# Eight-core encoder block: replicated parameters as single rows spread by TensorE, six constants made from the identity

## The chip, the cores and the metric

One Trainium2 chip, eight cores, one program. Each core computes 32 of the 256 tokens, with no traffic between cores. The metric is the device time of the slowest core in microseconds (us), from the start of the program to its end. PE is the matrix engine, DVE the vector engine, ACT the scalar engine, POOL the GpSimd engine and SP the engine that issues most DMAs; "partition" is one of the 128 rows of on-chip memory.

## What is computed

The reference is one layer of an encoder over 16 meta tokens and 256 tokens of width 2048, in float32:

```python
xn   = rms_norm(h, norm1_g)
proj = xn @ w_in                      # q, k, v of two attentions, two gates
lam  = exp(sum(lambda_q1*lambda_k1)) - exp(sum(lambda_q2*lambda_k2)) + 0.2
# differential attention: 8 heads, q and k normed per head with gains,
# softmax(s - slope*|distance|), p[0] - lam*p[1], output normed with a gain, times 0.8
# neighbourhood attention: 16 heads, window 8 x 16 on the token grid, bias table rpb
h    = h + (sig(g_da)*branch_da(o_da) + sig(g_na)*branch_na(o_na)) @ w_out
x2   = rms_norm(h, norm2_g)
# PEER: x2 @ w_query, top 16 of 128 twice, top 16 of the 256 sums, softmax,
# out = sum over 8 heads x 16 experts of g * gelu(x2 . u[e]) * v[e]
h    = h + peer(x2)
```

## The kernel before

All weights come as 128 chunks of 1 MB (128 partitions of 8192 bytes) in the order that PE uses them, into a ring of 8 slots (`w_slot`). SP issues them in one loop (L301 to L314): chunk n waits until chunk n - 8 has been used (`chunk_used`), and is then queued on the one DMA queue of SP, behind everything that was queued earlier. The order of the chunks (`chunk_order`) is eight groups "k, q, q" (chunks 0 to 23), eight groups "gate_da, gate_da, v" (24 to 47), then gate_na and kv_na (48 to 79), branch_da and branch_na, out, and query. After that POOL gathers 32 tiles of expert rows of 2 MB each with indirect DMAs on its own queue (L388, L394), and the gathers start while the last query chunks still arrive.

In the k, v and kv_na chunks float32 products are done in three parts: ACT rounds a half chunk to a short format (`w_hi`, L430, `cut_high`), DVE takes the rest (`w_lo`, L643, `cut_low`), and PE multiplies (L987, L992, `three_products`). ACT and DVE walk through a list of 64 such cuts, and every other piece of their work is written out by hand between calls `cut_high(n)` and `cut_low(n)`. Each engine runs its own list in order, so an instruction that waits holds everything behind it on its engine.

The start, in the order of SP: `gain1`, a quarter of the tokens (`hid`), chunk 0, three quarters of `hid`, chunk 1, then ten constants (L311, list `CONSTS`), chunks 2 to 5, eight parameters (L314, list `PARAMS`), chunk 6 and so on. The constants are full tiles of 128 partitions: the identity `ident` (64 KB), `same_token` (64 KB), `pick`, `iota`, `own_block`, `own_pair`, `own_half` (1 to 8 KB each), `distance` (136 KB, into `alibi[:, 3, :]`), `slope` (2 KB) and `mask` (56 KB). The parameters are `q_gain` and `k_gain` (32 KB each), `o_gain` (64 KB), `lambdas` (128 KB), `gain2` (256 KB), `h_own` (256 KB), `rpb` (224 KB) and `subk` (128 KB). Of these, the host has repeated `q_gain`, `k_gain`, `o_gain`, `lambdas` and `gain2` over the partitions, and `distance` and `mask` over four groups of 32 partitions.

Who uses them: PE multiplies the sums of squares by `same_token` in the second k group (L1055), DVE picks the diagonals (L666), which give `rstd`. DVE makes `qk_gain`, `o_gain`, `neg_lam` and `pv_sign` after the fourth k group's cuts are queued (L673 to L683), with one exponential on ACT (L449). POOL adds `mask` to `rpb` (L340), makes four `alibi` tiles (L346), and later the selectors from `same_token`. At the first v chunk ACT and DVE first cut the chunk and then copy the finished k products out of PSUM (L457, L458, L689), and PE starts the v products only when they are out (`k_out`), since both use the PSUM tile `kv`. `gain2` is used once, after the out chunks (L820).

Of the kernel before, what the change touches and what calls it, by code (L numbers as in the profile page):

```python
# [32 lines left out]
P = 128  # L33
# [24 lines left out]
RING = 8  # L58
# [3 lines left out]
Z_RING = 4  # L62
WAVES = 2
# [39 lines left out]
lam_dots lam_exp lam_done lam_col qk_gain_half qk_gain_ready og_ready rows_zeroed qz_zeroed  # L103
k_out q_out k_sq_ready q_sq_ready k_var q_var k_ln q_ln k_rstd q_rstd k_normed q_scaled q_normed qz_ready kt_ready
s_max s_neg p_exp p_inv p_coef p_normed pt_ready v_out
pv_da_done o_da_sq o_da_var o_da_ln o_da_rstd o_da_scaled o_da_out
kv_na_out kn_sq_ready kn_var kn_ln kn_rstd kn_normed kt_na_ready
rpb_ready alibi_ready last_rows_ready sn_ready sn_max sn_neg pn_exp pn_inv pn_normed pt_na_ready pv_na_done o_na_out o_turned
gate1_exp gate1_den gate1_ready gate2_exp gate2_den gate2_ready
m_half m_other m_ready m_turned h2_ready x2g_ready x2_turned ss2_ready ss2_done ln2_ready rstd2_ready  # L110
q2_ready q2_turned x2_ready x_hi_ready x_rest_ready x_lo_ready x_lo2_ready xp_pool xp_ready sel_ready
s_sb_ready top_step best_step decode_step best_shift routed e_ready e_spread idx_ready
g_exp g_sum_ready g_inv_ready g_ready g_wide_ready g_spread z_zeroed
bx_ready dot_done gelu_ready z_ready uv_used peer_done out_ready stored""".split()


def block_kernel(nc, a, out):

    ctx = ExitStack()
    with ctx:  # L120
# [90 lines left out]
        q_gain, k_gain, qk_gain = (place(n, [P, DH]) for n in ("q_gain", "k_gain", "qk_gain"))  # L211
        o_gain = place("o_gain", [P, P])
        lam_v, lam_w = place("lam_v", [P, 4, DH]), place("lam_w", [P, 2, DH])
        gain2, h_own = place("gain2", [P, GC]), place("h_own", [P, GC])
# [3 lines left out]
        lam_e, neg_lam, pv_sign = place("lam_e", [P, 2]), place("neg_lam", [P, 1]), place("pv_sign", [P, 1])  # L218
# [10 lines left out]
        s_max, s_neg, s_sum, s_inv = (place(n, [P, 4]) for n in ("s_max", "s_neg", "s_sum", "s_inv"))  # L229
        at_pt = cursor[0]  # L230
        pt = place("pt", [P, 4, 3, P])
        at_o = cursor[0]
# [28 lines left out]
        gain1_in, const_in, param_in = sem("gain1_in"), sem("const_in"), sem("param_in")  # L261
# [4 lines left out]
        CONSTS = ((ident, "ident"), (same_token, "same_token"), (pick, "pick"), (iota, "iota"),  # L266
                  (own_block, "own_block"), (own_pair, "own_pair"), (own_half, "own_half"),
                  (alibi[:, 3, :], "distance"), (slope, "slope"), (mask, "mask"))
        PARAMS = ((q_gain, "q_gain"), (k_gain, "k_gain"), (o_gain, "o_gain"), (lam_v, "lambdas"), (gain2, "gain2"),
                  (h_own, "h_own"), (rpb, "rpb"), (subk, "subk"))  # L270
# [25 lines left out]
        def _(sp):  # L296
# [4 lines left out]
            for n in range(N_CHUNKS):  # L301
                if n >= RING:

                    sp.wait_ge(chunk_used, n - RING + 1)
                sp.dma_start(w_slot[n % RING][:], a["weights"][n]).then_inc(landed[n % RING], 16)
                if n == 0:
                    for m in range(1, 4):
                        load_hid(m)
                if n == 1:
                    for tile, name in CONSTS:  # L310
                        sp.dma_start(tile[:], a[name]).then_inc(const_in, 16)  # L311
                if n == 5:
                    for tile, name in PARAMS:
                        sp.dma_start(tile[:], a[name]).then_inc(param_in, 16)  # L314
# [6 lines left out]
        def _(pool):  # L321
# [16 lines left out]
            pool.wait_ge(const_in, ALL_CONSTS)  # L338
            pool.wait_ge(ev["rows_zeroed"], 1)
# [12 lines left out]
            pool.wait_ge(ev["z_zeroed"], 1)  # L352
            for n, dst in enumerate((sel_low, sel_high)):
# [50 lines left out]
        def _(act):  # L404
# [45 lines left out]
            cut_high(FIRST_CUT["v"] - 10)  # L450
# [180 lines left out]
        def _(dve):  # L631
            dve.memset(eps[:], EPS).then_inc(ev["consts_set"], 1)
            dve.memset(ones[:], 1.0).then_inc(ev["consts_set"], 1)
            cuts = [0]
# [65 lines left out]
            dve.wait_ge(ev["qk_gain_ready"], 1)  # L700
# [38 lines left out]
            dve.wait_ge(ev["lam_col"], 1)  # L739
# [36 lines left out]
            dve.wait_ge(ev["og_ready"], 1)  # L776
# [43 lines left out]
            dve.tensor_tensor(x2g[:], h2[:], gain2[:], ALU.mult).then_inc(ev["x2g_ready"], 1)  # L820
# [8 lines left out]
            dve.tensor_tensor(x_cut[2][:], x_rest[:], x_cut[1][:].bitcast(F32), ALU.subtract).then_inc(ev["x_lo2_ready"], 1)  # L829

# [588 lines left out]
```

## Time and profile before

| what | us |
|---|---|
| median of 3 runs | 631.09 |
| lowest and highest of them | 624.91, 631.9 |
| the profiled execution | 629.71 |
| its span, slowest core (core 1) | 627.9 |
| spans of the eight cores | 625.6 to 627.9 |
| PE busy in the span | 460.9 (73%) |
| DMA moved | 205.72 MB, mean 328 GB/s |

The span runs from the first to the last instruction of a core; 1.8 us of the execution's own time lie around it. "DMA share" is the mean busy share of the core's 16 DMA engines; where it is 1.00, the stream of data is the limit, and where it is below while PE is busy all the time, PE is.

### The profile page before, as it was taken

What the parts mean: (1) busy time and instruction counts of PE and PEld (TensorE: products, weight loads), DVE (VectorE), ACT (ScalarE), POOL (GpSimd) and SP (SyncE); (2) the same over time, 40 slices, a digit from 0 to 9 for tenths busy, and PEclk for the clock granted to TensorE, in tenths of its full rate; (3) what the DMA queues carried; (4) which work ended last, traced back from release to release, by engine and by line L of the source; (5) the groups of instructions that cost most, each with busy time, mean ns of one, the idle gap of its engine ahead of it and who ended that gap; (6) DMA issues with size and microseconds to landing.
All of it is one profiled execution on the core that took longest, in us unless ns stands there. A gap on an engine that the chain in (4) does not pass through costs nothing.

```text
span 627.9 us, 6003 instructions; the slowest of 8 cores (625.6 to 627.9 us)
## 1 busy us (share of the span) xinstructions
PE 460.9 (73%) x2418; PEld 206.3 (33%) x2418; DVE 219.7 (35%) x371; ACT 130.2 (21%) x222; POOL 56.6 (9%) x70
## 2 busy tenths in 40 slices
PE   1879984999999989875656565654777666665755
PEld 1445651656555646531001002222221212121211
DVE  3512232623245766522000002140963434343334
ACT  4312122332135445420000003001311101010101
POOL 1330000000000040000000003020121111111110
PEclk9889997888888888867556656575575656567566
DMA  8999999999999999999999999999999999999994
GB/s 232 313 334 340 326 345 342 341 336 311 296 289 293 333 333 340 343 347 339 335 334 348 341 346 339 333 343 344 343 336 347 343 340 340 340 340 345 338 336 160
DMA packets 26812, 205.72 MB, mean 328 GB/s; under 512 B 4256, under 2 KB 5152, under 8 KB 6048
## 3 DMA queue, kind: packets, MB, share of 16 engines
q1 hardware_dynamic: 21888, 138.23, 66.0%
q0 software_dynamic: 4896, 67.11, 31.1%
q8 instruction: 19, 0.31, 0.2%
q14 instruction: 9, 0.07, 0.0%
HBM read 205.06 MB, written 0.26 MB: 327 GB/s over the span
## 4 chain that ended last, share of the span: by engine, by line
DMA 53%; PE 33%; DVE 4%; SPq 4%; issue 3%; ACT 2%; POOL 0%; POOLq 0%; DVEq 0%; ACTq 0%
DMA w_slot<-in_weights 30%; DMA uv_slot<-in_experts,expert 19%; PE kv L987 12%; PE kv L992 6%; PE side L971 4%; DMA uv_slot<-in_experts,last_rows 3%; PE mid L1278 2%; PE mid L1007 2%; PE kv L1267 2%; SPq L311 2%; DVE w_lo L643 1%; SPq L314 1%; PE kv L971 1%; ACT w_hi L430 1%; PE mid L1120 1%
## 5 line engine op out<-in xcount | busy, mean ns | idle before, releaser
L940 DVE CUSTOM_DVE_ANT_0 junk<-uv_slot,kv 128x1024 f32<-128x1024 f32 x64 | 75.6, 1219 | 117.3 <-DMA uv_slot<-in_experts,expert 92.3
L643 DVE TENSOR_TENSOR w_lo<-w_slot,w_hi 128x1024 fp32r<-128x1024 f32 x64 | 77.3, 1234 | 91.0 <-ACT w_hi L430 91.0
L987 PE MATMUL kv<-w_hi,tok_hi 128*128 128x512 f32 (+1 forms) x192 | 70.2, 451 | 29.4 <-DVE tok_lo L658 12.6
L430 ACT ACTIVATE w_hi<-w_slot 128x1024 fp32r<-128x1024 f32 x64 | 65.9, 1052 | 96.3 <-DMA w_slot<-in_weights 77.8
L987 PE MATMUL kv<-w_hi,tok_lo 128*128 128x512 f32 (+1 forms) x192 | 67.1, 435 | 0.0
L992 PE MATMUL kv<-w_lo,tok_hi 128*128 128x512 f32 (+1 forms) x192 | 60.8, 429 | 1.6 <-DVE w_lo L643 1.6
L1278 PE MATMUL mid<-uv_slot,z 128*32 128x512 f32 x256 | 57.9, 996 | 3.1 <-DMA uv_slot<-in_experts,last_rows 3.1
L1267 PE MATMUL kv<-xp,sel_high 96*128 96x512 f32 x64 | 35.4, 669 | 31.2 <-DVE dot L940 31.2
L987 PEld LDWEIGHTS kv<-w_hi,tok_hi 128*128 128x128 f32 (+1 forms) x192 | 37.8, 208 | 59.4 <-issue 42.1
L1267 PE MATMUL kv<-xp,sel_low 96*128 96x512 f32 x64 | 33.9, 647 | 26.3 <-DVE dot L940 26.3
L987 PEld LDWEIGHTS kv<-w_hi,tok_lo 128*128 128x128 f32 (+1 forms) x192 | 39.9, 208 | 11.3
L388 POOL DMA_INDIRECT uv_slot<-in_experts,expert x30 | 28.4, 947 | 167.9 <-PE mid L1278 126.3
L992 PEld LDWEIGHTS kv<-w_lo,tok_hi 128*128 128x128 f32 (+1 forms) x192 | 38.5, 202 | 13.6 <-DVE w_lo L643 3.2
L971 PE MATMUL kv<-w_slot,m_t 128*32 128x512 f32 x128 | 28.8, 997 | 18.1 <-DMA w_slot<-in_weights 17.3
L617 ACT ACTIVATE act_t<-dot 128x1 f32<-128x1 f32 x32 | 9.4, 295 | 156.6 <-DVE dot L940 156.6
L1220 PE MATMUL kv<-w_slot,x_t 128*32 128x256 f32 x256 | 27.1, 577 | 19.0 <-DMA w_slot<-in_weights 19.0
L971 PE MATMUL kv<-w_slot,o_t 128*32 128x512 f32 x128 | 27.0, 943 | 17.7 <-DMA w_slot<-in_weights 17.0
L971 PE MATMUL side<-w_slot,tok_f 128*32 128x512 f32 x256 | 38.4, 710 | 2.0 <-DMA w_slot<-in_weights 2.0
L1267 PEld LDWEIGHTS kv<-xp,sel_high 96*128 96x128 f32 x64 | 15.2, 292 | 67.0 <-DVE dot L940 66.8
L1267 PEld LDWEIGHTS kv<-xp,sel_low 96*128 96x128 f32 x64 | 15.1, 286 | 54.1 <-DVE dot L940 53.6
L1220 PEld LDWEIGHTS kv<-w_slot,x_t 128*32 128x32 f32 x256 | 9.6, 153 | 33.6 <-DMA w_slot<-in_weights 25.4
L368 POOL CAST xp<-x_cut 32x512 fp32r<-32x512 f32 x8 | 5.7, 714 | 153.4 <-ACT x_cut L580 152.9
(206 smaller groups left out, 275.1 us busy)
## 6 DMA issues: line engine op xcount, KB each, us to landing
w_slot<-in_weights SPq DMA_DIRECT2D x128, 1024.0 KB, 16.6
hid<-in_hid SPq DMA_DIRECT2D x4, 544.0 KB, 11.0
uv_slot<-in_experts,expert POOLq DMA_INDIRECT x30, 24.7
gain<-in_gain SPq DMA_DIRECT2D x1, 256.0 KB, 14.0
h_own<-in_h_own SPq DMA_DIRECT2D x1, 256.0 KB, 13.9
out_h<-out_sb SPq DMA_DIRECT2D x1, 256.0 KB, 2.1
rpb<-in_rpb SPq DMA_DIRECT2D x1, 224.0 KB, 13.9
alibi<-in_distance SPq DMA_DIRECT2D x1, 136.0 KB, 9.2
```

Of the source, the lines that this page charges most:

```text
L311: sp.dma_start(tile[:], a[name]).then_inc(const_in, 16)
L388: pool.indirect_dma_start(uv_of(i)[:], None, a["experts"], bass.IndirectOffsetOnAxis(ap=expert[:, wave, u:u + 1], axis=0)) \
L430: act.activation(w_hi[i % SPLITS][:], w_slot[n % RING][:, first:first + 1024], ACT.Copy).then_inc(ev["hi_ready"], 1)
L643: dve.tensor_tensor(w_lo[i % SPLITS][:], w_slot[n % RING][:, first:first + 1024], w_hi[i % SPLITS][:].bitcast(F32), ALU.subtract).then_inc ...
L940: dve.tensor_tensor_reduce(junk[:, half], uv_of(i)[:, half], kv[:, half], 1.0, 0.0, ALU.mult, ALU.add, dot[:, i, b:b + 1]).then_inc(ev["do ...
L971: ins = pe.matmul(bank[g * OWN:(g + 1) * OWN, :], lhs, w[:, g * GC:(g + 1) * GC], start=first, stop=last, skip_group_check=True)
L987: pe.matmul(kv[0:size, base + 512 * h:base + 512 * (h + 1)], tok[:, k, first:first + size], hi[:, 512 * h:512 * (h + 1)], start=k == 0 and ...
L992: ins = pe.matmul(kv[0:size, base + 512 * h:base + 512 * (h + 1)], tok_hi[:, k, first:first + size], lo[:, 512 * h:512 * (h + 1)], start=F ...
L1007: ins = pe.matmul(mid[g * OWN:(g + 1) * OWN, 0:256], tok_f[:, k, 1, :], w[:, 1024 * c + 256 * g:1024 * c + 256 * (g + 1)], start=k == 0, s ...
L1220: ins = pe.matmul(query[wave][g * OWN:(g + 1) * OWN, :], x2_t[:, k % 4, k // 4 * OWN:(k // 4 + 1) * OWN], w[:, 1024 * c + 256 * g:1024 * c ...
L1267: ins = pe.matmul(kv[:, g * GC:(g + 1) * GC], pair, xp[:, g * GC:(g + 1) * GC], start=True, stop=True)
L1278: ins = pe.matmul(mid[g * OWN:(g + 1) * OWN, :], z[:, i % Z_RING, OWN - 1 - u:2 * OWN - 1 - u], uv_of(i)[:, D + g * GC:D + (g + 1) * GC], ...
```

## The change

Constants: only `ident`, `slope` and 32 rows each of `distance` and `mask` are loaded, the last two side by side into `near_rows`. DVE makes `token_of`, `own_block`, `own_pair`, then `same_token`, `own_half` and `pick` from `ident` by sums and one copy, and `iota` by 16 memsets. PE spreads `near_rows` over the four groups of partitions with `same_token` in the sixth k group, and ACT copies the two results out. Parameters: the gains and lambdas are loaded as single rows on one partition, DVE combines them there, PE spreads 257 numbers with a row of ones, and DVE copies them out. `gain2` is loaded as one row of 8 KB during kv_na (at chunk 88), spread by PE into the PSUM tile `mid` ahead of the out chunks, and read from there. DVE's third to fifth cuts are moved behind the making of the constants. The host's arrays are the same; the DMAs read parts of them. The diff, cut to its core:

```diff
+        CONSTS = ((ident[:], a["ident"]), (slope[:], a["slope"]),
+                  (near_rows[:, 0:L], a["distance"][0:OWN, :]), (near_rows[:, L:L + NA_KEYS], a["mask"][0:OWN, :]))
+        PARAMS = ((q_row[:], a["q_gain"].rearrange("(s r) d -> r s d", s=2)[0:1]),
+                  (k_row[:], a["k_gain"].rearrange("(s r) d -> r s d", s=2)[0:1]),
+                  (o_row[:], a["o_gain"][0:1, :]), (lam_v[:], a["lambdas"][0:1]),
+                  (h_own[:], a["h_own"]), (rpb[:], a["rpb"]), (subk[:], a["subk"]))
...
+                if n == DONE["kv_na"] + RING:
+                    sp.dma_start(gain2_row[:], a["gain2"].rearrange("(g r) d -> r g d", g=GROUPS)[0:1]).then_inc(gain2_in, 16)
...
             pool.wait_ge(const_in, ALL_CONSTS)
+            pool.wait_ge(ev["near_out"], 2)
...
             act.activation(lam_e[:], lam_e[:], ACT.Exp).then_inc(ev["lam_exp"], 1)
-            cut_high(FIRST_CUT["v"] - 10)
+            cut_high(2)
+            act.wait_ge(ev["near_wide"], 1)
+            act.activation(alibi[:, 3, :], turn0[:, 0:L], ACT.Copy).then_inc(ev["near_out"], 1)
+            act.activation(mask[:], turn0[:, L:L + NA_KEYS], ACT.Copy).then_inc(ev["near_out"], 1)
+            cut_high(FIRST_CUT["v"] - 12)
...
+            for n in range(TOPK):
+                dve.memset(iota[:, n:n + 1], float(n)).then_inc(ev["iota_set"], 1)
...
-            times_gain(0); low(0); cut_low(2); times_gain(1); times_gain(2); low(1); times_gain(3); low(2); low(3); cut_low(3)
+            times_gain(0); low(0); cut_low(2); times_gain(1); times_gain(2); low(1); times_gain(3); low(2); low(3)
             dve.wait_ge(const_in, ALL_CONSTS)
+            for dst, blocks in ((token_of, "p (g t) -> p t g"), (own_block, "p (b u) -> p b u"), (own_pair, "p (a u) -> p u a")):
+                inner = {"p (g t) -> p t g": dict(t=OWN), "p (b u) -> p b u": dict(u=TOPK), "p (a u) -> p u a": dict(u=PAIRS)}[blocks]
+                dve.tensor_reduce(dst[:], ident[:].rearrange(blocks, **inner), AX.X, ALU.add).then_inc(ev["marks"], 1)
+            dve.wait_ge(ev["marks"], 2)
+            dve.tensor_copy(same_token[:].rearrange("p (g t) -> p g t", g=GROUPS),
+                            token_of[:].unsqueeze(1).broadcast_to([P, GROUPS, OWN])).then_inc(ev["marks"], 1)
+            dve.tensor_reduce(own_half[:], own_block[:].rearrange("p (g h) -> p h g", h=2), AX.X, ALU.add).then_inc(ev["marks"], 1)
+            dve.tensor_reduce(pick[:], own_block[:].rearrange("p (a s h) -> p s a h", a=2, s=2), AX.XY, ALU.add).then_inc(ev["marks"], 1)
+            cut_low(3)
+            dve.wait_ge(ev["marks"], MARKS)
             dve.wait_ge(ev["ms_done"], 1)
...
+            dve.scalar_tensor_tensor(shared_row[:, 0:2 * DH], q_row[:].rearrange("p s d -> p (s d)"), DH ** -0.5,
+                                     k_row[:].rearrange("p s d -> p (s d)"), ALU.mult, ALU.mult).then_inc(ev["row_parts"], 1)
+            dve.tensor_scalar(shared_row[:, 2 * DH:2 * DH + P], o_row[:], 1.0 - LAM_INIT, None, ALU.mult).then_inc(ev["row_parts"], 1)
             dve.wait_ge(ev["lam_exp"], 1)
+            dve.scalar_tensor_tensor(shared_row[:, 2 * DH + P:2 * DH + P + 1], lam_e[:, 1:2], -LAM_INIT, lam_e[:, 0:1],
+                                     ALU.add, ALU.subtract).then_inc(ev["row_parts"], 1)
...
+            cut_low(2)
+            dve.wait_ge(ev["rows_wide"], 1)
+            for s in range(2):
+                half = slice(s * DH, (s + 1) * DH)
+                dve.tensor_copy(qk_gain[half, :], side[half, half]).then_inc(ev["rows_out"], 1)
+            dve.tensor_copy(o_gain[:], side[:, 2 * DH:2 * DH + P]).then_inc(ev["rows_out"], 1)
+            dve.scalar_tensor_tensor(pv_sign[:], side[:, 2 * DH + P:2 * DH + P + 1], pick[:, 1:2], pick[:, 0:1], ALU.mult, ALU.add) \
+                .then_inc(ev["rows_out"], 1)
+            cut_low(FIRST_CUT["v"] - 12)
...
-            dve.tensor_tensor(x2g[:], h2[:], gain2[:], ALU.mult).then_inc(ev["x2g_ready"], 1)
+            dve.wait_ge(ev["gain2_wide"], 1)
+            dve.tensor_tensor(x2g[:], h2[:], mid[:], ALU.mult).then_inc(ev["x2g_ready"], 1)
...
+                elif j == 5:
+                    pe.wait_ge(const_in, ALL_CONSTS)
+                    pe.matmul(turn0[:, 0:L], same_token[0:OWN, :], near_rows[:, 0:L], start=True, stop=True)
+                    pe.matmul(turn0[:, L:L + NA_KEYS], same_token[0:OWN, :], near_rows[:, L:L + NA_KEYS], start=True, stop=True) \
+                        .then_inc(ev["near_wide"], 1)
+                    pe.wait_ge(ev["diag_done"], 4)
+                    pe.wait_ge(ev["ones_row_set"], 1)
+                    pe.wait_ge(ev["row_parts"], 3)
+                    pe.matmul(side[:, 0:2 * DH + P + 1], ones_row[:], shared_row[:], start=True, stop=True).then_inc(ev["rows_wide"], 1)
...
-                    pe.wait_ge(ev["diag_done"], 4)
+                    pe.wait_ge(ev["rows_out"], 4)
+                    pe.wait_ge(ev["near_out"], 2)
...
             pe.wait_ge(free_of("M"), TURN["M"] // 2 + 1)
+            pe.wait_ge(gain2_in, 16)
+            for g in range(GROUPS):
+                ins = pe.matmul(mid[g * OWN:(g + 1) * OWN, :], ones_row[:, 0:OWN], gain2_row[:, g, :], start=True, stop=True,
+                                skip_group_check=True)
+            ins.then_inc(ev["gain2_wide"], 1)
```

## Rows read from the trace of the kernel before

**Rows 1.** The page, the span in 40 equal slices of 15.7 us.
```profile
PEclk9889997888888888867556656575575656567566
...
GB/s 232 313 334 340 326 345 342 341 336 311 296 289 293 333 333 340 343 347 339 335 334 348 341 346 339 333 343 344 343 336 347 343 340 340 340 340 345 338 336 160
```

**Rows 2.** Busy time by stretch; the last three columns: granted clock, DMA share, GB/s.
```profile
5.00:40.00 35.00, 23.52 (x146) 14.19 (x146) 13.82 (x24) 12.31 (x13) 8.11 (x11) 0.95 0.98 314
40.00:105.00 65.00, 55.59 (x352) 33.30 (x352) 15.88 (x29) 12.74 (x15) 3.10 (x4) 0.93 1.00 337
105.00:150.00 45.00, 39.85 (x225) 25.36 (x225) 20.35 (x17) 16.51 (x21) 0.00 (x0) 0.78 0.99 342
150.00:210.00 60.00, 59.71 (x343) 35.27 (x340) 27.23 (x39) 24.10 (x43) 0.00 (x0) 0.81 0.94 291
210.00:610.00 400.00, 272.98 (x1326) 95.39 (x1325) 134.44 (x248) 61.46 (x124) 44.27 (x51) 0.62 1.00 341
```

**Rows 3.** The chain that ended last, 88 to 112 us: start, us, what.
```profile
88.52 16.91 DMA w_slot<-in_weights
...
105.45 1.06 ACT w_hi L430
...
107.68 1.22 DVE w_lo L643
108.90 1.21 DVE k_all L689
...
110.15 2.08 PE kv L987 x4
```

**Rows 4.** SP's issues in order of time, 4 to 28 us: start, us, what.
```profile
5.08 0.75 SPq L305 DMA_DIRECT2D w_slot<-in_weights  x1
...
12.29 3.55 SPq L311 DMA_DIRECT2D slope<-in_slope  x1
15.88 0.45 SPq L311 DMA_DIRECT2D mask<-in_mask  x1
...
17.32 0.67 SPq L305 DMA_DIRECT2D w_slot<-in_weights  x1
...
25.45 2.69 SPq L314 DMA_DIRECT2D subk<-in_subk  x1
```

**Rows 5.** The DMAs of rows 4, each in its stretch: KB, us to landing.
```profile
w_slot<-in_weights SPq DMA_DIRECT2D x1, 1024.0 KB, 13.7
...
mask<-in_mask SPq DMA_DIRECT2D x1, 56.0 KB, 5.2
...
w_slot<-in_weights SPq DMA_DIRECT2D x1, 1024.0 KB, 13.4
...
subk<-in_subk SPq DMA_DIRECT2D x1, 128.0 KB, 12.6
```

**Rows 6.** Timeline, single instructions near in form to the added ones.
```profile
0.85 0.09 DVE L633 MEMSET ones<- 128x32 f32 x1
...
28.19 0.38 ACT L443 ACTIVATE part<-turn 128x272 f32<-128x272 f32 x1
...
36.49 0.73 PE L1055 MATMUL side<-part,same_token 128*128 128x272 f32 x2
...
413.13 0.69 DVE L883 TENSOR_REDUCE route<-eqv 128x32 f32<-128x512 f32 x1
...
414.06 0.29 DVE L924 TENSOR_TENSOR e_wide<-expert_f,own_block 128x128 f32<-128x128 f32 x1
```

**Rows 7.** Timeline, idle time where the added work falls (in brackets).
```profile
9.04 1.18 DVE L652 TENSOR_SCALAR hid<-hid,gain 128x272 f32<-128x272 f32 x4 [8.11 <-ACT hid_sq L435]
...
28.31 2.46 DVE L643 TENSOR_TENSOR w_lo<-w_slot,w_hi 128x1024 fp32r<-128x1024 f32 x2 [6.68 <-ACT w_hi L430]
...
102.31 1.31 PE L971 MATMUL side<-w_slot,tok_f 128*32 128x512 f32 x8 [2.01 <-DMA w_slot<-in_weights]
...
338.21 1.69 PE L971 MATMUL kv<-w_slot,m_t 128*32 128x512 f32 x8 [2.14 <-DMA w_slot<-in_weights]
```

More of the change, by code:

```diff
@@ L210, in block_kernel @@
         gain1 = place("gain1", [P, KC])
-        q_gain, k_gain, qk_gain = (place(n, [P, DH]) for n in ("q_gain", "k_gain", "qk_gain"))
+        ones_row = place("ones_row", [1, P])
+        gain2_row = place("gain2_row", [1, GROUPS, GC], at=at_tok)
+        token_of = place("token_of", [P, OWN])
+        qk_gain = place("qk_gain", [P, DH])
         o_gain = place("o_gain", [P, P])
-        lam_v, lam_w = place("lam_v", [P, 4, DH]), place("lam_w", [P, 2, DH])
-        gain2, h_own = place("gain2", [P, GC]), place("h_own", [P, GC])
+        h_own = place("h_own", [P, GC])
         rpb = place("rpb", [P, 4, NA_KEYS])
@@ L217, in block_kernel @@
         ones, eps = place("ones", [P, OWN]), place("eps", [P, 1])
-        lam_e, neg_lam, pv_sign = place("lam_e", [P, 2]), place("neg_lam", [P, 1]), place("pv_sign", [P, 1])
+        lam_e, pv_sign = place("lam_e", [1, 2]), place("pv_sign", [P, 1])
         part = place("part", [P, L])
@@ L260, in block_kernel @@
         hid_in = [sem(f"hid_in{n}") for n in range(4)]
-        gain1_in, const_in, param_in = sem("gain1_in"), sem("const_in"), sem("param_in")
+        gain1_in, gain2_in, const_in, param_in = (sem(n) for n in ("gain1_in", "gain2_in", "const_in", "param_in"))
         chunk_used = sem("chunk_used")
@@ L264, in block_kernel @@
         ev = {n: sem(n) for n in EVENTS}
[L266 to L270, printed above, removed]
+        CONSTS = ((ident[:], a["ident"]), (slope[:], a["slope"]),
[4 more added lines that the diff above has]
+                  (h_own[:], a["h_own"]), (rpb[:], a["rpb"]), (subk[:], a["subk"]))
         ALL_CONSTS, ALL_PARAMS = 16 * len(CONSTS), 16 * len(PARAMS)
@@ L309, in _ @@
                 if n == 1:
-                    for tile, name in CONSTS:
-                        sp.dma_start(tile[:], a[name]).then_inc(const_in, 16)
+                    for tile, rows in CONSTS:
+                        sp.dma_start(tile, rows).then_inc(const_in, 16)
                 if n == 5:
-                    for tile, name in PARAMS:
-                        sp.dma_start(tile[:], a[name]).then_inc(param_in, 16)
+                    for tile, rows in PARAMS:
+                        sp.dma_start(tile, rows).then_inc(param_in, 16)
+                if n == DONE["kv_na"] + RING:
+                    sp.dma_start(gain2_row[:], a["gain2"].rearrange("(g r) d -> r g d", g=GROUPS)[0:1]).then_inc(gain2_in, 16)
             sp.wait_ge(ev["out_ready"], 1)
@@ L352, in _ @@
             pool.wait_ge(ev["z_zeroed"], 1)
+            pool.wait_ge(ev["marks"], MARKS)
             for n, dst in enumerate((sel_low, sel_high)):
```

35 lines of the change are left out of this document (17 added, 18 removed).

## The prediction

> **What bounds the kernel now.** I read the slices first, then the stretches, the chain, and SP's issues with their landings. The slices show a data stream at about 340 GB/s nearly throughout; it is lower in the first two slices, in the four from 141 to 204 us and in the last [rows 1]. The stretches say why. From 40 to 105 us the DMA share is 1.00 at 337 GB/s, and PE is idle for 9.4 of 65 us: the stream is the limit. From 150 to 210 us PE is busy for 59.71 of 60 us at a granted clock of 0.81 and the share falls to 0.94, 291 GB/s: there PE is the limit and the slots of the ring come free too late. From 210 to 610 us the share is 1.00 again at 341 GB/s: the stream is the limit for 400 us [rows 2].
>
> So the end comes like this. The v products start when the first v chunk has landed at 105.4 us (88.52 + 16.91) and 4.7 us of cuts and copies behind it are done, at 110.15 us [rows 3]; PE then runs without a pause, until the stream catches up near 210 us; then a fixed number of bytes follows at full rate. Time that is won before 105.4 us moves the landing of that chunk, hence the start of the v products, hence the end, by the same amount. Time won or lost on PE before that point does nothing as long as PE is back in time: it is idle from 103.62 to 110.15 us [rows 3, 7]. Small work on any engine after 210 us is behind a stream whose queue holds up to eight chunks.
>
> **The bytes removed.** Ahead of the first v chunk the constants shrink from 350 KB to ident 64, slope 2, distance 34 and mask 14, that is 114 KB: 236 KB less. (The full tiles of distance and mask are 136 and 56 KB; 32 of 128 partitions are a quarter.) Of the parameters 512 KB go, less 2.5 KB of rows that stay: 509 KB less. Together 745 KB or 0.763 MB. At the 341 GB/s of a full stream [rows 2] that is 2.2 us. This is the lower bound of the term.
>
> **The time that they took.** The tiles have short rows, and the stream ran slower while they passed. Chunk 1 landed at 5.08 + 13.7 = 18.8 us, the last constant at 15.88 + 5.2 = 21.1 us [rows 4, 5]. The ten constants took 2.3 us for 0.36 MB, about 156 GB/s. Two thirds of their bytes and three quarters of their rows go (1280 rows of a partition to 320), so 1.5 to 1.7 us go: I take 1.6. Chunk 4 landed at 17.32 + 13.4 = 30.7 us and the last parameter, subk, at 25.45 + 12.6 = 38.1 us [rows 4, 5]. In these 7.4 us came chunk 5 (1.05 MB at 341 GB/s, 3.1 us) and the parameters, 4.3 us for 1.15 MB. Of their bytes 45% go: 1.9 us. The sum is 3.5 us. The upper bound: from 5 to 40 us the stream moved 314 instead of 341 GB/s [rows 2], which is 35 x 27 / 341 = 2.8 us lost; if all of it came from the removed rows, 2.2 + 2.8 = 5.0 us would be won. I take 3.5, between 2.2 and 5.0, since it comes from the landings themselves.
>
> SP issues seven DMAs fewer there (18 to 11). I give that nothing, as the queue was never empty: every one of these DMAs landed 5 to 14 us after its issue [rows 5], and SP was held for 3.55 and 2.69 us at slope and subk [rows 4], where it stood against a full queue. A rule speaks for more. The Trainium skill (page "DMA: Bandwidth & Descriptors", section "Anatomy of one DMA — SWDGE (gpsimd) path") gives each DMA of that path a fixed cost of about 2.0 us besides its bytes. As an estimate from that page, seven fewer would be worth 14 us if such costs stood in a row, and the sum 629.7 - 2.2 - 14 = 613.5 us. The trace does not agree that they do: ten constants landed within 2.3 us of each other and of chunk 1 [rows 4, 5].
>
> **The work added, early.** All of it lies ahead of 105 us or behind 210 us.
> - DVE, 17 memsets of at most 0.09 us each, 1.5 us, in an idle stretch of 8.11 us before the tokens come [rows 6, 7]. Nothing.
> - DVE, six operations on 128 x 128 or less for the marks. The trace has no such reduction; by the nearest rows one is 0.29 (128x128) and at most 0.69 us (a reduction of 512) [rows 6], so 1.7 to 4.1 us. I take 1.7 us, as the sizes are those of the smaller. DVE was idle for 6.68 us before the cut at 28.31 [rows 7], that is from 21.6, and the constants have landed by then (21.1 before, some 1.6 us sooner now). The marks end near 23.4 us, the cut that they precede is due near 26.7. Behind them on DVE stand that cut and the picking of the diagonals, and PE's product with same_token comes only at 36.49 [rows 6]. Nothing; at the upper bound still nothing.
> - PE in the sixth k group: products 272, 112 and 257 wide. One of 272 takes 0.73 us [rows 6], so at most 2.2 us. PE has 6.5 us of room before the v products [rows 3, 7]. Queued behind its wait for `row_parts` are two q chunks and all later ones; the parameters landed at 38 us and PE is there near 78, so it doesn't wait. Nothing. If that wait did last, only what exceeds some 4.3 us would reach the end.
> - ACT, two copies of at most 0.38 us [rows 6], behind a wait for these products, ahead of the seventh k group's cut. ACT may be late by a few tenths; the same room on PE takes it.
> - DVE, four small copies out of PSUM, at most 0.29 us each, 1.2 us, in the same place. PE's first gate_da chunk waits for them 20 us later. POOL makes alibi some 40 us later than before, near 85 us; the scores that use it come after the v products have begun. Nothing.
>
> **The work added, late.** gain2 is 8 KB on SP's queue, one issue. PE's four products into `mid` are as wide as a chunk's, which took 1.69 us in one row of the out stage [rows 7]; PE stands in front of landed chunks there and had caught up by 338.21, when it was idle for 2.14 us again [rows 7]. x2g reads PSUM instead of SBUF and the operation stays the same size. Behind both, the stream has its queue: nothing.
>
> **The sum.** 629.71 - 3.5 = 626.2 us for the profiled execution; its span would be 624.4. The profiled execution lies 1.4 us below the median of the runs shown (631.09); from the median the same sum is 627.6. I give the middle of the two, 626.9 us, 0.5% below before. A measurement of this kernel tells a change of about 1% (6.3 us) from none.
>
> **The rivals.**
> - SP's issuing is the limit, not the bytes. Then the start of chunk 2 moves up by what SP spends less: from 5.83 to 16.33 us ten constants are issued [rows 4]; four, at the 0.75 us of the issue ahead of them, would take 3.0, so 7.5 us, and one parameter less is 0.7. It speaks for it that chunk 2 is issued 11 us after chunk 1; against it, the share of 0.98 from 5 to 40 us [rows 2] and the landings 13 us behind the issues. 629.7 - 8.2 = 621.5 us, 1.3% faster. 0.07. The skill's rule above would be the same in kind; 0.02.
> - PE gets a higher clock in the v stage. The stream lost 60 x (341 - 291) / 341 = 8.8 us there [rows 2]; at the full clock PE would need 81% of its time and the stream would not wait. With the 3.5 us, 617.4 us. Nothing in the change thins PE's work there, and the clock stood at 0.81 in all of it, also with a pause of 6.5 us just ahead. 0.05.
> - PE gets a lower clock in the v stage: slower. The place is the stretch from 110 to 210 us, the one where PE sets the pace. A clock of 0.70 in place of 0.81 makes its 100 us into 116, and after the 3.5 us the time is 642 us. It is slower than before from a clock of about 0.78 on (100 x 0.81 / 0.78 is 3.8 us more), and slower by over 1% below about 0.74. For it: the granted clock goes down to 0.5 and 0.6 in later slices [rows 1]; PE's products are added 25 us earlier and shift when it is busy. Against it: those later slices are ones in which PE waits often. 0.07.
> - The change doesn't shorten the stream. The short rows may have passed beside the large ones, or the v start may hang on something else than the landing; then 629.7, or 631 with 1 us of added waits. Against it: the landings of [rows 5] go up in the order of issue. 0.13.
> - The forecast, 2.2 to 5.0 us won, 624.7 to 628.9 by the bounds: 0.66.
>
> **How the numbers follow.** Faster by over 1%: the first two rivals, 0.09 + 0.05, 0.14. Slower by over 1%: most of the third, 0.05, and some allowance within the fourth for a wait I don't see, 0.02: 0.07. Within 1%: 0.79. The range takes the forecast's bounds on either base, 624.7 to 628.9, adds the runs' own spread (624.91 to 631.9 before), and reaches to the first rival: 620 to 632.5 us. Outside stay the higher clock, most of the lower one and the page's rule, under 0.2.
>
> **What would show it.** Right: 205.0 MB moved instead of 205.72; the first v cut of ACT at about 101.9 us instead of 105.45 and the first v product at 106.6; 210 to 610 us at a share of 1.00; DVE's marks done before 26 us with an idle time behind them; PE idle before the v products for 3 us or more; the sum of the stages after 110 us unchanged at 517.8 us (627.9 - 110.15). Wrong: the first v cut moves by under 1 us (the bytes didn't count) or over 6 us (issuing did); the v stage takes more or less than before at another clock, and the end doesn't follow its start; a wait for `rows_wide`, `near_wide` or `marks` shows as a long idle time with engines queued behind.

## The result, and the profile after

| | before | after |
|---|---|---|
| median of 13 runs, us | 630.98 | 625.31 |
| lowest and highest, us | 624.91, 632.06 | 623.46, 627.42 |
| the profiled execution, us | 629.71 | 625.15 |
| its span, slowest core, us | 627.9 | 623.3 |
| first v cut of ACT, mean of the eight cores, us | 105.0 | 100.5 |

The ratio is 0.9914 with a 95% interval of 0.9893 to 0.9936: 0.9% faster, 4.6 to 5.7 us, where 3.5 were forecast. Some executions of either kernel fall into a slower state, in which the cores of one die (0 to 3 or 4 to 7) take longer at a lower clock: the ratios, spans and shares given here and below are of the others alone, the medians of all. In the changed kernel line numbers have moved; L1025 and L1030 are the three products, L442 and L662 the cuts, L726 DVE's copy of the k products.

The page of the changed kernel, its slices of 15.6 us, beside [rows 1]:
```profile
PEclk9888887788899999875566556575575655556566
...
GB/s 233 330 346 342 344 323 345 340 308 303 287 298 318 343 341 349 337 346 326 336 343 342 349 323 345 340 350 346 342 347 341 333 338 346 340 334 339 342 343 177
DMA packets 25056, 204.97 MB, mean 329 GB/s; under 512 B 3102, under 2 KB 3520, under 8 KB 4292
```
The bytes fell by 0.75 MB as worked out. The second slice moved 330 instead of 313 GB/s and the third 346 instead of 334: beside the missing bytes, that is where the time comes from. The hollow from 125 to 200 us is still there.

Stretches of the slowest core (last columns: granted clock, DMA share, GB/s), beside [rows 2]:
```profile
5.00:40.00 35.00, 24.55 (x150) 14.72 (x151) 16.32 (x32) 13.37 (x14) 6.28 (x9) 0.90 0.99 328
40.00:100.00 60.00, 60.00 (x343) 35.98 (x345) 15.56 (x32) 12.11 (x16) 6.97 (x5) 0.81 1.00 339
100.00:150.00 50.00, 46.22 (x258) 28.00 (x254) 20.75 (x19) 17.99 (x24) 0.00 (x0) 0.77 0.97 323
150.00:210.00 60.00, 58.44 (x346) 34.25 (x339) 30.35 (x41) 24.71 (x43) 0.00 (x0) 0.91 0.94 306
210.00:610.00 400.00, 271.90 (x1318) 90.08 (x1316) 133.26 (x250) 59.99 (x123) 44.26 (x51) 0.62 1.00 341
```
From 5 to 40 us the stream now moves 328 GB/s where it moved 314; from 210 us on it is full as before. On this core PE had a granted clock of 0.81 already from 40 us and no idle time at all from there to 100 us.

The chain of the same core, beside [rows 3]:
```profile
87.87 13.01 DMA w_slot<-in_weights
...
100.90 1.07 ACT w_hi L442
...
103.13 1.22 DVE w_lo L662
104.35 1.21 DVE k_all L726
...
105.60 3.78 PE kv L1025 x8
```
The first v chunk lands at 100.88, and the v products start 4.7 us later, at 105.60, by the same steps as before. So 4.5 us (110.15 - 105.60) are won at this point; the end of the slowest core moved by 4.6 us (627.9 - 623.3). From the first v product to the end are 517.7 us (623.3 - 105.60), before 517.8.

SP's issues, beside [rows 4]:
```profile
4.70 0.78 SPq L313 DMA_DIRECT2D w_slot<-in_weights  x1
...
7.54 0.49 SPq L319 DMA_DIRECT2D near_rows<-in_mask  x1
...
12.11 1.85 SPq L322 DMA_DIRECT2D k_row<-in_k_gain  x1
...
16.16 0.44 SPq L322 DMA_DIRECT2D subk<-in_subk  x1
```
and the landings of the issues at 4.70 and 7.54, chunk 1 and the last constant, beside [rows 5]:
```profile
w_slot<-in_weights SPq DMA_DIRECT2D x1, 1024.0 KB, 14.2
...
near_rows<-in_mask SPq DMA_DIRECT2D x1, 14.0 KB, 12.5
```
They landed at 18.9 and 20.0 us, 1.1 us apart where it was 2.3.

The constants are all issued at 8.0 us instead of 16.3, the parameters at 16.6 instead of 28.1, and yet the first v chunk came only 4.5 us sooner. That speaks against issuing as what it waited for; tiny_issues_back below tests it.

The marks on DVE, and the cut behind them, with its idle time:
```profile
21.52 0.37 DVE L685 TENSOR_REDUCE token_of<-ident 128x32 f32<-128x128 f32 x1
21.81 0.28 DVE L685 TENSOR_REDUCE own_block<-ident 128x8 f32<-128x128 f32 x1
22.00 0.37 DVE L685 TENSOR_REDUCE own_pair<-ident 128x16 f32<-128x128 f32 x1
22.29 0.62 DVE L687 COPY same_token<-token_of 128x128 f32<-128x128 f32 x1
...
27.68 2.46 DVE L662 TENSOR_TENSOR w_lo<-w_slot,w_hi 128x1024 fp32r<-128x1024 f32 x2 [4.77 <-ACT w_hi L442]
```
They start at 21.52 and are over by 22.91, in 1.4 us (1.7 were forecast), and DVE is idle again for 4.77 us. The spreading on PE, and PE's idle time before the v products:
```profile
76.22 0.84 PE L1096 MATMUL turn<-near_rows,same_token 32*128 32x272 f32 x2
76.89 0.41 PE L1097 MATMUL turn<-near_rows,same_token 32*128 32x112 f32 x2
77.14 0.71 PE L1102 MATMUL side<-shared_row,ones_row 1*128 1x257 f32 x2
77.34 0.40 ACT L464 ACTIVATE alibi<-turn 128x272 f32<-128x272 f32 x1 [9.09 <-PE turn L1097]
...
105.60 1.22 PE L1025 MATMUL kv<-w_hi,tok_hi 128*128 128x512 f32 x2 [3.78 <-DVE k_all L726]
```
1.6 us of products, no wait among them, and 3.8 us of room left. The four products for gain2 (x8 instructions) took 1.93 us, and PE was idle again three chunks later.

One thing the single profile before didn't show: cores differ. Span and mean clock of the cores in one execution of the changed kernel:
```profile
core 0: 616.4 us, clock 0.736
core 1: 614.4 us, clock 0.739
...
core 3: 623.3 us, clock 0.695
```
The v stage, 110 to 190 us, of core 0 and then of core 3, in the columns of the stretches above:
```profile
110.00:190.00 80.00, 79.60 (x533) 47.61 (x535) 35.11 (x49) 30.16 (x52) 0.00 (x0) 1.00 1.00 339
...
110.00:190.00 80.00, 80.00 (x482) 48.45 (x484) 27.71 (x38) 21.85 (x37) 0.00 (x0) 0.83 0.94 306
```
Core 0 had a granted clock of 1.00 (2.4 GHz) in the v stage, its stream never paused (share 1.00), and it was 6.9 us shorter than core 3 at 0.83, with the stream at 306 GB/s. In the profile before, all eight cores had 0.81 or 0.82 there. Whether the change has to do with it is the first question for the runs.

### The profile page after: what moved, and what is told of

The parts are those of the page before. It is cut to its first block, busy times and chain, and to the rows that moved or that the text cites. A ratio compares the mean times of both kernels' runs of the same rounds, so it can differ in the third digit from the quotient of the medians.

```text
span 623.3 us, 6055 instructions; the slowest of 8 cores (614.4 to 623.3 us)
## 1 busy us (share of the span) xinstructions
PE 468.1 (75%) x2432; PEld 204.8 (33%) x2432; DVE 221.8 (36%) x397; ACT 130.7 (21%) x224; POOL 58.7 (9%) x70
## 4 chain that ended last, share of the span: by engine, by line
DMA 51%; PE 36%; DVE 5%; issue 3%; SPq 2%; ACT 1%; POOL 0%; POOLq 0%; DVEq 0%
DMA w_slot<-in_weights 32%; DMA uv_slot<-in_experts,expert 16%; PE kv L1025 13%; PE kv L1030 7%; DMA uv_slot<-in_experts,last_rows 3%; PE side L1009 3%; PE kv L1320 3%; PE mid L1045 2%; PE mid L1331 2%; DVE w_lo L662 1%; PE turn L1009 1%; PE kv L1009 1%; DVE junk L978 1%; SPq L322 1%; ACT w_hi L442 1%
## 5 line engine op out<-in xcount | busy, mean ns | idle before, releaser
L662 DVE TENSOR_TENSOR w_lo<-w_slot,w_hi 128x1024 fp32r<-128x1024 f32 x64 | 77.3, 1237 | 69.8 <-ACT w_hi L442 69.3
L1025 PE MATMUL kv<-w_hi,tok_hi 128*128 128x512 f32 (+1 forms) x192 | 68.5, 441 | 20.1 <-DVE tok_lo L677 12.6
L442 ACT ACTIVATE w_hi<-w_slot 128x1024 fp32r<-128x1024 f32 x64 | 65.8, 1053 | 75.8 <-DMA w_slot<-in_weights 62.9
L1025 PE MATMUL kv<-w_hi,tok_lo 128*128 128x512 f32 (+1 forms) x192 | 65.4, 425 | 0.0
L1030 PE MATMUL kv<-w_lo,tok_hi 128*128 128x512 f32 (+1 forms) x192 | 59.5, 422 | 2.7 <-DVE w_lo L662 2.6
L1025 PEld LDWEIGHTS kv<-w_hi,tok_hi 128*128 128x128 f32 (+1 forms) x192 | 36.4, 201 | 50.2 <-issue 35.3
L1009 PE MATMUL kv<-w_slot,o_t 128*32 128x512 f32 x128 | 30.5, 1049 | 17.6 <-DMA w_slot<-in_weights 16.9
L1030 PEld LDWEIGHTS kv<-w_lo,tok_hi 128*128 128x128 f32 (+1 forms) x192 | 37.8, 199 | 14.6 <-DVE w_lo L662 4.4
L1025 PEld LDWEIGHTS kv<-w_hi,tok_lo 128*128 128x128 f32 (+1 forms) x192 | 38.7, 201 | 10.9
L1273 PE MATMUL kv<-w_slot,x_t 128*32 128x256 f32 x256 | 27.0, 579 | 18.9 <-DMA w_slot<-in_weights 18.9
L1009 PE MATMUL side<-w_slot,tok_f 128*32 128x512 f32 x256 | 36.1, 672 | 2.8 <-DMA w_slot<-in_weights 2.8
```

The lines of the kernel that those rows point to most:

```text
L442: act.activation(w_hi[i % SPLITS][:], w_slot[n % RING][:, first:first + 1024], ACT.Copy).then_inc(ev["hi_ready"], 1)
L662: dve.tensor_tensor(w_lo[i % SPLITS][:], w_slot[n % RING][:, first:first + 1024], w_hi[i % SPLITS][:].bitcast(F32), ALU.subtract).then_inc ...
L1009: ins = pe.matmul(bank[g * OWN:(g + 1) * OWN, :], lhs, w[:, g * GC:(g + 1) * GC], start=first, stop=last, skip_group_check=True)
L1025: pe.matmul(kv[0:size, base + 512 * h:base + 512 * (h + 1)], tok[:, k, first:first + size], hi[:, 512 * h:512 * (h + 1)], start=k == 0 and ...
L1030: ins = pe.matmul(kv[0:size, base + 512 * h:base + 512 * (h + 1)], tok_hi[:, k, first:first + size], lo[:, 512 * h:512 * (h + 1)], start=F ...
L1273: ins = pe.matmul(query[wave][g * OWN:(g + 1) * OWN, :], x2_t[:, k % 4, k // 4 * OWN:(k // 4 + 1) * OWN], w[:, 1024 * c + 256 * g:1024 * c ...
```

## The experiments

Each run lists the mean clock and the span of every core, so two numbers are given besides the time: the mean span of cores with a mean clock of 0.72 or less ("lower", meant to be those that are PE-limited in the v stage) and above ("higher"), over the timed executions of a kernel. The mean clock stands in for that of the v stage: in the profiled executions it puts all but three cores into the right group, and two of the three are in k_out_first_late_parameters. Share is that of the higher cores. "First cut" is the start of ACT's first v cut, as a mean of the eight cores of the profiled execution. Runs in one block were made on the same chip beside the same runs of the kernel before. In block 1 the changed kernel itself didn't run; tiny_issues_back, which equals it to 0.3 us, stands in for it. In block 2 nothing does, so there the kernel before of that block is the only measure that is free of the chip.

| run | median us | ratio to before (95%) | first cut | lower | higher | share |
|---|---|---|---|---|---|---|
| changed kernel, first | 625.31 | 0.9914 (0.9893 to 0.9936) | 100.5 | 621.6 | 615.6 | 0.28 |
| before, block 1 | 630.37 | | | 626.7 | 620.5 | 0.46 |
| short_rows_back | 629.24 | 0.9978 (0.9948 to 1.0008) | 104.2 | 625.9 | 619.5 | 0.60 |
| long_rows_back | 626.61 | 0.9944 (0.9914 to 0.9973) | 102.6 | 624.1 | 618.1 | 0.52 |
| tiny_issues_back | 625.16 | 0.9918 (0.9884 to 0.9952) | 100.5 | 621.6 | 615.3 | 0.46 |
| spreading_left_out | 625.19 | 0.9937 (0.9906 to 0.9967) | 100.1 | 621.8 | 616.0 | 0.49 |
| before, block 2 | 628.60 | | | 626.5 | 621.3 | 0.74 |
| short_constants_back | 624.97 | 0.9959 (0.9922 to 0.9995) | 103.0 | 624.2 | 618.1 | 0.80 |
| k_out_first | 621.66 | 0.9881 (0.9857 to 0.9905) | 100.8 | 618.7 | 616.3 | 0.67 |
| late_parameters | 620.29 | 0.9861 (0.9837 to 0.9884) | 99.0 | 618.5 (one) | 616.4 | 0.98 |
| k_out_first_late_parameters | 621.21 | 0.9872 (0.9850 to 0.9894) | 98.9 | 617.0 | 617.0 | 0.79 |
| before, block 3 | 625.48 | | | 622.9 | 621.1 | 0.98 |
| changed_again | 620.96 | 0.9925 (0.9896 to 0.9954) | 100.7 | none | 616.6 | 1.00 |
| six_marks_back | 621.80 | 0.9939 (0.9919 to 0.9958) | 102.1 | 620.7 | 617.6 | 0.98 |
| near_rows_back | 621.24 | 0.9939 (0.9914 to 0.9963) | 101.7 | 621.3 | 617.2 | 0.95 |
| k_out_first_in_before | 624.63 | 1.0002 (0.9982 to 1.0023) | 104.4 | 624.2 | 621.1 | 0.98 |

In k_out_first_late_parameters ACT cut the chunk late on two cores, behind its copies of the k products; the other six have a mean of 98.9 as well.

**short_rows_back.** All the removed traffic put back, in its old short rows, into a spare tile (13 loads; two of them):

```diff
+                    sp.dma_start(spare[:, 0:128], a["same_token"]).then_inc(param_in, 16)
...
+                    sp.dma_start(spare[:, 1068:1580], a["gain2"]).then_inc(param_in, 16)
```

> The changed kernel with all removed DMA traffic put back, in its old short rows, into a spare tile that nobody reads (8 loads ahead of the constants, 5 ahead of the parameters); the work on PE, DVE and ACT stays that of the changed kernel. Theory (the whole gain is the time that the short rows took in the stream): ACT's first v cut goes back from 100.5 (mean of the cores) to 105.0 us, and the time from 625.3 to about 630 us, a ratio of 0.999 to 1.000 to the kernel before. Rival 1 (part of the gain comes from DVE, PE or their clock): the first cut returns but the time stays below 628, with some cores at a clock above 0.9 in the v stage. Rival 2 (bytes alone at full rate): first cut at 102.7, time 627.5.

Beside tiny_issues_back the first cut went back by 3.7 us, to 104.2, and the spans by 4.3 and 4.2 us. The time is 629.2, and the interval holds 1. So most of the gain is traffic. Of the kernel before, 0.46 of the cores in this block had the higher clock too, so it isn't a clock that only the changed kernel gets. Some 0.8 to 1.0 us (105.0 to 104.2, 626.7 to 625.9, 620.5 to 619.5) did not come back; by the ratio's interval it may be nothing, and it stays open.

**long_rows_back.** The same bytes in two loads of long rows:

```diff
+                    sp.dma_start(spare[0:32, 0:1888], a["weights"][0][0:32, 0:1888]).then_inc(param_in, 16)
...
+                    sp.dma_start(spare[32:96, 0:2036], a["weights"][0][32:96, 0:2036]).then_inc(param_in, 16)
```

> The changed kernel with the same number of bytes (0.763 MB) put back in two loads of long rows, 32 rows of 7552 bytes ahead of the constants and 64 of 8144 ahead of the parameters. Theory (short rows cost about twice their bytes): first v cut at 100.5 + 2.2 = 102.7 us, time 627.5, ratio 0.995. Rival (the number of bytes is all): the same as the run with short rows, 105.0 us and 630. Rival (the number of issues is what counted): two issues more, so no change, 100.5 and 625.3.

First cut plus 2.0 us beside tiny_issues_back, spans plus 2.5 and 2.8: the full-rate price of 0.763 MB (2.2 us) to some tenths. The same bytes in short rows cost 3.7 to 4.3. The difference, 1.4 to 1.8 us, is about a third of the gain. It is put down to the length of the rows; the two loads also go to 32 and 64 partitions in place of 96 and 128, and that alone was not tried.

**tiny_issues_back.** Seven issues, almost no bytes:

```diff
+                    sp.dma_start(spare[0:1, 0:16], a["iota"][0:1, :]).then_inc(param_in, 16)
+                    sp.dma_start(spare[1:2, 0:16], a["iota"][1:2, :]).then_inc(param_in, 16)
...
+                    sp.dma_start(spare[6:7, 0:16], a["iota"][6:7, :]).then_inc(param_in, 16)
```

> The changed kernel with seven loads of 64 bytes added, six ahead of the constants and one ahead of the parameters: SP issues as many DMAs as before the change, nearly no bytes. Theory (the queue was never empty, issuing is free): first v cut at 100.5 to 100.8 us, time 625.3. Rival (SP's issuing was part of the gain): 7 x 0.65 us of issuing moves the first v cut by 1 to 4.5 us, time 626.5 to 630.

No difference: first cut 100.54 against 100.50, spans 621.6 and 615.3. SP issued chunk 2 at 10.4 us instead of 8.1, and nothing came of it. Issuing is free here.

**spreading_left_out.** The added products and copies gone, loads as changed. It leaves out the distances, the masks, the gains and lambda; memsets set them to fixed numbers:

```diff
-                    pe.matmul(turn0[:, 0:L], same_token[0:OWN, :], near_rows[:, 0:L], start=True, stop=True)
...
-                    pe.matmul(side[:, 0:2 * DH + P + 1], ones_row[:], shared_row[:], start=True, stop=True).then_inc(ev["rows_wide"], 1)
...
+            for tile, value in ((alibi[:, 3, :], 40.0), (mask[:], 0.0), (qk_gain[:], 1.0), (o_gain[:], 1.0), (pv_sign[:], 0.5)):
+                pool.memset(tile, value).then_inc(ev["set_by_hand"], 1)
```

> The changed kernel without the added products on PE (near_rows, shared_row, gain2) and the copies behind them; bias distance, mask, gains and sign are set by memsets on POOL, so it leaves out the masks, the slopes' distances, the gains and lambda. The loads stay as changed. Theory (the added work lies in PE's room ahead of the v products): PE's idle time before the v products grows by 1.5 to 1.8 us, the first v product stays where it is (within 0.3 us), time 625.3, ratio 0.991. Rival (the added products reach the end): 1.5 to 3 us faster, 622.5 to 624.

Spans 621.8 and 616.0, time 625.19: the added work costs nothing. PE's idle time before the v products was 6.41 us on this run's slowest core, on another core and with another clock in the k stage than the 3.78 above, so the growth by 1.5 us isn't shown by it.

**short_constants_back.** The first eight of the thirteen loads alone, the constants (first and last of them):

```diff
+                    sp.dma_start(spare[:, 0:128], a["same_token"]).then_inc(param_in, 16)
...
+                    sp.dma_start(spare[32:P, 444:556], a["mask"][32:P, :]).then_inc(param_in, 16)
```

> The changed kernel with only the constants' removed traffic put back in its short rows (236 KB in 8 loads, many of 4 to 512 bytes a row). The run with all of it back moved the first v cut by 3.7 us. By the prediction's split (1.6 us for the constants, 1.9 for the parameters) the first v cut moves by 1.6 to 1.7 us, from 100.5 to 102.1, and the time to 627. Rival (the parameters carry nearly all of it): under 1 us, time below 626.2. Rival (the constants' many short rows carry most): over 2.3 us.

First cut plus 2.5 us. For the spans this block has only the kernel before, which the changed kernel beats by 5.1 us at the lower clock (block 1) and 4.5 to 5.2 at the higher (blocks 3 and 1); here 2.3 (626.5 - 624.2) and 3.2 us (621.3 - 618.1) of that are left. So the constants carry 2.8 us by the lower and 1.3 to 2.0 by the higher cores. By the first cut the rival is right, and the parameters are left with 1.2 of the 3.7 us, though two thirds of the bytes are theirs; by the higher cores' spans the split of 1.6 and 1.9 stays possible. The slower stream is seen behind the constants too: as a mean of the eight cores it moved 295 GB/s from 5 to 20 us and 321 from 20 to 40, where the changed kernel moves 315 and 338. At 341 GB/s these are 0.9 and 1.0 us, and with 0.7 for the bytes it makes 2.6.

**six_marks_back and near_rows_back.** The eight loads in two parts: the first six alone, and the last two alone, which are

```diff
+                    sp.dma_start(spare[32:P, 172:444], a["distance"][32:P, :]).then_inc(param_in, 16)
+                    sp.dma_start(spare[32:P, 444:556], a["mask"][32:P, :]).then_inc(param_in, 16)
```

> The changed kernel with only the six small constants' loads put back (same_token, pick, iota, own_block, own_pair, own_half: 86 KB in 768 rows of 8 to 512 bytes). With all constants' traffic back the spans grew by 2.5 us. Theory (the number of short rows counts): 768 of 960 rows, 2.0 us, spans of 623.6 and 617.6 by clock. Rival (the bytes count, at whatever reduced rate): 86 of 230 KB, 0.9 us, spans 622.5 and 616.5.

> The changed kernel with only 96 rows each of distance and mask put back (144 KB in 192 rows of 1088 and 448 bytes). Theory (number of short rows): 0.5 us, spans 622.1 and 616.1. Rival (bytes): 1.6 us, spans 623.2 and 617.2.

Beside changed_again, the first cut moved by 1.4 and 1.0 us (102.1, 101.7 against 100.7), the spans of the higher cores by 1.0 and 0.6, with a standard error of 0.3 and 0.4 over the executions. On core 4 of six_marks_back the cut came at 105.02; the other seven have a mean of 101.7, 1.0 us later than changed_again. Together that is 1.6 us by the spans and 2.4 by the first cut. Neither theory holds alone: by rows the marks should cost 2.0 us, by bytes the near rows 1.6, and both cost less. How the two share the price isn't settled by so small differences. The 86 KB of the six marks cost 1.0 to 1.4 us, where 86 KB at 341 GB/s are 0.26.

**changed_again.** The changed kernel once more, without an edit, beside the last two and the kernel before.

> The changed kernel itself, once more, as the measure for the three runs beside it. If the gain is 4.5 to 5 us on cores of either clock: ratio 0.991 to 0.993, cores at the lower clock in the v stage near a span of 621.6, those at the higher near 615.6. If it came from a clock that the kernel before did not get, the kernel before would have no cores at the higher clock at all, and its fast cores would not be 5 us behind the changed kernel's.

On this chip nearly every core of either kernel had the higher clock in the v stage; core 3:
```profile
110.00:190.00 80.00, 79.58 (x535) 47.15 (x534) 36.49 (x48) 30.80 (x54) 0.00 (x0) 1.00 1.00 338
150.00:210.00 60.00, 56.76 (x416) 32.73 (x408) 32.00 (x44) 28.93 (x49) 3.35 (x7) 1.00 1.00 339
```
The kernel before is 625.48 there and the changed one 620.96: both 4 to 5 us below the first measurement, and the gain is again 4.5 us (621.1 to 616.6 by spans). So the clock moves the level, and hardly the gain, which was 5.1 and 5.2 us by spans in block 1.

**k_out_first.** The copies of the k products ahead of the first v chunk's cuts, on ACT and DVE alike:

```diff
-            cut_high(2)
-
             act.wait_ge(ev["rstd_ready"], 1)
...
             act.activation(k_all[:, 2048:2304], mid[:, 0:256], ACT.Copy, scale=rstd[:, 2:3]).then_inc(ev["k_out"], 1)
+            cut_high(2)
```

> The changed kernel with ACT and DVE copying the finished k products out before they cut the first v chunk, not after. Theory (on the cores that set the time, PE is the limit from the first v product to about 200 us, and the v products start 4.7 us behind the landing of their chunk): the first v product starts 1.2 us behind the landing, 3.5 us earlier, and the end of those cores follows, 625.3 - 3.5 = 621.8 us, ratio 0.986; cores at a clock of 0.95 or more in the v stage, where the stream has only some 1.6 us of holes, gain at most 1.6 us. Rival (the stream's bytes alone set the end, so that the landing matters and the v start doesn't): 625.3.

Its slowest core, first cut and first v product:
```profile
100.32 2.01 ACT L442 ACTIVATE w_hi<-w_slot 128x1024 fp32r<-128x1024 f32 x2 [5.26 <-DMA w_slot<-in_weights]
...
101.53 1.19 PE L1023 MATMUL kv<-w_hi,tok_hi 128*128 128x512 f32 x2 [3.26 <-ACT w_hi L442]
```
The v products start 1.2 us behind the cut in place of 4.7. Cores at the lower clock end at 618.7 instead of 621.6, 2.9 us earlier; cores at the higher clock stay (616.3 against 615.6 to 616.6). Measured from the kernel before of their own blocks it comes to the same: 7.8 against 5.1 us at the lower clock, 5.0 against 4.5 to 5.2 at the higher. The time came out at 621.66 as expected, though with a share of 0.67 higher cores, so part of it is the chip: the ratio is 0.9881 where 0.986 was expected. It is the only one of the further edits whose gain the cores bear out.

**k_out_first_in_before.** The same edit in the kernel before: `cut_high(2)` moved behind the copy into `k_all[:, 2048:2304]`, and DVE's `cut_low` for that chunk likewise.

> The kernel before with only the order changed: ACT and DVE copy the k products out ahead of the first v chunk's cuts. Theory: the first v product starts 1.2 us behind the landing of its chunk in place of 4.7; cores at the lower clock end 3 us earlier (626.5 to 623.5), those at the higher clock stay (620.5), so the time is 625.5 to 626, ratio 0.993 to 0.995. Rival (the gain seen in the changed kernel needs its earlier landing): ratio 1.00.

The ratio is 1.0002. By it alone the rival won, but the run fell on the chip where 0.98 of the cores had the higher clock, and on those nothing was expected to change: 621.1 against 621.1. What the edit does to the kernel before at the lower clock isn't shown.

**late_parameters.** rpb, h_own and subk out of the start, into the v stage:

```diff
+        LATE = ((rpb[:], a["rpb"]), (h_own[:], a["h_own"]), (subk[:], a["subk"]))
...
+                if n in LATE_AT:
+                    tile, rows = LATE[LATE_AT.index(n)]
+                    sp.dma_start(tile, rows).then_inc(late_in, 16)
```

> The changed kernel with rpb, h_own and subk (608 KB, 0.62 MB in rows of 1024 to 2048 bytes) loaded at chunks 46, 49 and 52, in the stretch where the stream waits for free slots, in place of ahead of chunk 6. Theory (bytes ahead of the first v chunk count, bytes in the holes of 150 to 210 us don't, on the cores at the lower clock): first v cut 1.8 to 2.2 us earlier, at 98.4, time 623.2, ratio 0.988. Rival (a byte is a byte wherever it stands): first cut earlier, but the end of the slow cores stays, 625.3.

The first cut came at 99.0, 1.5 us sooner and not the forecast 1.8 to 2.2. But 0.98 of the cores had the higher clock in this kernel's runs and 0.74 in those of the kernel before beside it, and the ratio of 0.986 is flattered by that. On the higher cores the span is 616.4, no better than the changed kernel's 615.6 to 616.6: their stream has no holes, and a byte moved is a byte still. On the lower ones there is one core in 48. The gain of this edit is not shown.

**k_out_first_late_parameters.** The two edits above together.

> Both edits together. The holes of the stream on the cores at the lower clock are some 6.6 us in the changed kernel, so both gains still fit (3.5 us of earlier v products, 2.1 us of moved bytes): 625.3 - 5.6 = 619.7 us, ratio 0.983. Cores at the higher clock have no holes left and end near 614 plus 1.8 us of execution around the span. Rival (the two gains overlap, as the moved bytes fill the holes that the earlier start would close): 621 to 622.

The time is the rival's, 621.2; its reason isn't shown. The "lower" cores end at 617.0 like the others, but that group is mixed: in the profiled execution cores 6 and 7 had mean clocks of 0.704 and 0.701 and yet 0.97 and 0.99 in the v stage. The two that had 0.81 there, cores 4 and 5, still had holes in their stream and ended at 617.5 and 619.5, beside 618.4 and 619.9 of the two cores at 0.82 in k_out_first:
```profile
110.00:190.00 80.00, 80.00 (x473) 47.72 (x465) 28.72 (x41) 24.77 (x44) 1.15 (x1) 0.81 0.98 330
...
110.00:190.00 80.00, 80.00 (x479) 47.21 (x472) 27.00 (x39) 22.88 (x39) 1.14 (x1) 0.81 0.97 322
```
The slowest core of this execution, at 620.0, was one at the higher clock (1.00 in the v stage). Neither edit takes bytes out of the stream of such cores, which would be why the time of the slowest of eight doesn't fall further.

## Why the prediction was right, and what was off

- *What bounds the kernel*: right. The landing of the first v chunk, 4.7 us of cuts and copies, PE, then a full stream: the same steps stand in the chain after, and in the runs that put traffic back (short_rows_back, long_rows_back, short_constants_back) the lower cores' end moved with the first cut. Only for the cores at the higher clock the reasoning was another than I gave: their stream is full from start to end, so that bytes count wherever they stand, and the landing of one chunk doesn't. For bytes removed both come to the same, 4.5 to 5.2 us; k_out_first tells them apart.
- *The bytes*, 2.2 us: right (2.0 to 2.8 in long_rows_back).
- *The time that they took*, 3.5 us: a little low. Put back, the same traffic cost 3.7 us by the first cut and 4.2 to 4.3 by the spans, and the change won 4.5 to 5.2; the 0.8 to 1.0 us between the two stay open. I read the constants' price from the 2.3 us between the landings of chunk 1 and of the last constant and took two thirds of it, 1.6. The landings after show 1.2 us saved in that interval, and short_constants_back puts 2.5 us on the constants by the first cut (1.3 to 2.8 by the spans). My interval couldn't see all of it: the stream is slower from 20 to 40 us as well. My upper bound of 5.0 lies near the measured gain, but that is partly luck. It took the whole shortfall of the stream from 5 to 40 us as due to the removed rows, and only half of it went: 314 GB/s became 328 and not 341, which is 14 x 35 / 341 = 1.4 us of the 2.8, and 3.6 with the bytes.
- *Issues at nothing*: right (tiny_issues_back). The Trainium skill (page "DMA: Bandwidth & Descriptors", section "Anatomy of one DMA — SWDGE (gpsimd) path") has its fixed cost of about 2.0 us for DMAs that GpSimd issues; the ones here are issued by SP. No such cost adds up in SP's queue: seven loads more moved the first cut by 0.0 us.
- *The added work at nothing*: right by spreading_left_out. The margins were as worked out: marks over at 22.9 (23.4), PE's products 1.6 us (at most 2.2), x2g from PSUM 0.69 us as before.
- *The clock*: I gave 0.05 to a higher clock and 0.07 to a lower one as effects of the change. Neither was; but the higher clock exists in both kernels, and I didn't know it from a profile in which all eight cores had 0.81. I priced it at 8.8 us; the cores of the kernel before show 6.2 in block 1 (626.7 to 620.5) and 5.2 in block 2 (626.5 to 621.3).
- *The number*: 626.9 forecast, 625.31 measured. By the medians the change won 5.7 us, 2.2 more than the 3.5; about 1 us of that is the term above, and in part it may be the slowest core's clock, as 0.28 of the cores were at the higher one in these runs and none in the profile before. The base of 630.4 us, the mean of profile and median, lay 0.6 under the measured median of 630.98 and by luck hid that much of the miss.

## What to carry to other kernels

Where a DMA stream is full, replicated constants can cost more than their bytes: here 0.76 MB in rows of 8 to 2048 bytes took 3.7 to 4.3 us, in long rows 2.0 to 2.8. Load one row and let idle engines spread it. To price such traffic, don't stop at the gap between two landings: the stream was slower behind it too. Its shortfall over the whole stretch is an upper bound, of which half came back here. And where the slowest of eight cores sets the time, look at the span and clock of each: an edit can help only the cores at one clock.

## What was not expected of the hardware

The granted clock in the v stage was 1.00 (2.4 GHz) on some cores and 0.81 to 0.83 on others of the same execution, with PE busy for 79.6 us of 80 on the first and 80.0 on the others, and neighbouring cores (0 and 1, 2 and 3, 4 and 5, 6 and 7) mostly went together. The share of cores at the higher clock was 0.46, 0.74 and 0.98 for the kernel before in the three blocks, and its median followed: 630.4, 628.6 and 625.5 us. That is as much as the change itself, and why each time is set against the kernel before of its own block. Six small constants of 86 KB took as long as 0.34 to 0.48 MB of a full stream (1.0 to 1.4 us).
